# Eight transposes of a head's probabilities, placed singly behind the matmuls of a product

### What does this kernel compute?

```python
SEQ = 4096; D_MODEL = 1024; N_MEM = 256; MEM_HEADS = 4; MEM_HEAD_DIM = 128

h = rms_norm(x, pre_norm[i])
proj = h @ w_in[m][j]
p = proj[..., :pm]
gate = proj[..., pm:pm + BRANCH_W]
mq = proj[..., pm + BRANCH_W:]
mix = short_conv_mixer(p, conv_a[j])
mem_o = memory_cross_attention(mq, mem, mem_norm[i], w_mem_kv[i])
y = (jnp.concatenate([mix, mem_o], axis=-1) * jax.nn.silu(gate)) @ w_out[i]
x = x + rms_norm(y, post_norm[i])

def memory_cross_attention(q_p, mem, mem_g, w_kv):
    ...
    s = jnp.einsum('bthd,bmhd->bhtm', q, k).astype(jnp.float32) * (MEM_HEAD_DIM ** -0.5)
    p = jax.nn.softmax(s, axis=-1)
    o = jnp.einsum('bhtm,bmhd->bthd', p.astype(v.dtype), v)
```

### Which lines change?

The function that turns a head's probabilities now issues one transpose at a time, chosen by an index. The product of the step behind which the row stood calls it behind each of its 12 matmuls, from the fifth on: eight matmuls are each followed by one transpose. The waits of the turn stand ahead of its first transpose, inside the product, and the semaphore that tells of the turn is raised by the last one, which follows the last matmul. The transposes themselves, their order and their data are as before.

```diff
+TURN_FROM = 4
...
-            def product(dst, left, right, first, last):
+            def product(dst, left, right, first, last, between=None):
                 (a, b), (c, d) = left, right
                 nc.tensor.matmul(dst, a, c, start=first, stop=False, skip_group_check=True)
+                if between:
+                    between(0)
                 nc.tensor.matmul(dst, a, d, start=False, stop=False, skip_group_check=True)
-                return nc.tensor.matmul(dst, b, c, start=False, stop=last, skip_group_check=True)
+                if between:
+                    between(1)
+                op = nc.tensor.matmul(dst, b, c, start=False, stop=last, skip_group_check=True)
+                if between:
+                    between(2)
+                return op
...
-            def multiply(p, r):
+            def multiply(p, r, turning=None):
...
-                    op = product(dst, w, y, k == tiles[0] and r in (R1, R5, R2), k == tiles[-1])
+                    op = product(dst, w, y, k == tiles[0] and r in (R1, R5, R2), k == tiles[-1],
+                                 None if turning is None else lambda j, k=k: turn(turning, 3 * k + j - TURN_FROM))
...
-            def turn(n):
-                pe.wait_ge(probs_done, (n + 1) * SUB)
-                if n:
-                    pe.wait_ge(mem_gated, n)
-                for s in range(SUB):
-                    for a in range(MT):
-                        op = nc.tensor.transpose(probs_t[:, a, s * P:(s + 1) * P], probs[:, n % 2, s, a * P:(a + 1) * P], ident[:])
-                op.then_inc(turned_done, 1)
+            def turn(n, j):
+
+                if not 0 <= j < SUB * MT:
+                    return
+                s, a = divmod(j, MT)
+                if j == 0:
+                    pe.wait_ge(probs_done, (n + 1) * SUB)
+                    if n:
+                        pe.wait_ge(mem_gated, n)
+                op = nc.tensor.transpose(probs_t[:, a, s * P:(s + 1) * P], probs[:, n % 2, s, a * P:(a + 1) * P], ident[:])
+                if j == SUB * MT - 1:
+                    op.then_inc(turned_done, 1)
...
-                    multiply(p, r)
+                    multiply(p, r, TURN_AT.index(step) if m + 1 == MACROS and step in TURN_AT else None)
...
-                            if step == TURN_AT[n]:
-                                turn(n)
```

### What did one profiled run look like?

One profiled execution on the slowest core, in us unless ns is written; L12 is line 12 of the kernel. 1 busy time (PEld: TensorE's weight loads), 2 busy tenths in 40 slices (PEclk: granted clock), 3 DMA queues, 4 the chain that ended last, 5 costly groups with the idle time before them and its releaser, 6 DMA issues. The chain is left out here.

```text
span 2186.3 us, 26536 instructions
## 1 busy us (share of the span) xinstructions
PE 2155.6 (99%) x9820; PEld 1784.4 (82%) x9820; DVE 1209.1 (55%) x1819; ACT 746.6 (34%) x1312; POOL 174.7 (8%) x285
## 2 busy tenths in 40 slices
PE   8999999999999999999999999999999899999998
PEld 7888888888888887888887878888887688888887
DVE  7668767533335353354345337575754655666665
ACT  5444333411221342221123233535441533333333
POOL 0000000000000000101000000101010111111110
PEclk9999999999999999999999999999999999999999
DMA  6897777677766778988877666656567766666665
GB/s 241 307 337 274 274 273 267 241 259 268 241 218 215 270 264 303 344 296 270 288 238 263 229 218 196 217 197 222 196 205 298 291 250 231 235 235 230 239 236 192
DMA packets 157103, 550.33 MB, mean 252 GB/s; under 512 B 18032, under 2 KB 18064, under 8 KB 153904
## 3 DMA queue, kind: packets, MB, share of 16 engines
q1 hardware_dynamic: 122048, 416.34, 54.1%
q0 software_dynamic: 34928, 132.30, 17.5%
HBM read 404.90 MB, written 143.67 MB: 251 GB/s over the span
## 5 line engine op out<-in xcount | busy, mean ns | idle before, releaser
L1709 PE MATMUL banks<-hop_hi,slots 128*128 128x512 f32 x2184 | 852.9, 391 | 6.9 <-DMA slots<-w_split 6.4
L1710 PE MATMUL banks<-hop_lo,slots 128*128 128x512 f32 x2184 | 850.3, 389 | 0.0
L1711 PE MATMUL banks<-hop_hi,slots 128*128 128x512 f32 x2184 | 850.0, 389 | 0.0
L1709 PEld LDWEIGHTS banks<-hop_hi,slots 128*128 128x128 f32 x2184 | 410.2, 188 | 95.5 <-DMA slots<-w_split 10.9
L1711 PEld LDWEIGHTS banks<-hop_hi,slots 128*128 128x128 f32 x2184 | 410.0, 188 | 85.5
L1710 PEld LDWEIGHTS banks<-hop_lo,slots 128*128 128x128 f32 x2184 | 410.2, 188 | 83.0
L1709 PE MATMUL banks<-hop_hi,out_slot 128*128 128x512 f32 x448 | 176.0, 393 | 2.5 <-issue 1.4
L1711 PE MATMUL banks<-hop_hi,out_slot 128*128 128x512 f32 x448 | 175.7, 392 | 0.0
L1710 PE MATMUL banks<-hop_lo,out_slot 128*128 128x512 f32 x448 | 175.7, 392 | 0.0
L1365 DVE TENSOR_TENSOR out_slot<-out_raws,out_slot 128x768 fp32r<-128x768 f32 x112 | 107.2, 957 | 100.9 <-ACT out_slot L945 100.9
L1422 DVE TENSOR_TENSOR u<-banks,u 128x512 f32<-128x512 f32 x54 | 37.3, 690 | 210.4 <-PE banks L1711 210.3
(11 more groups left out here) (186 smaller groups left out, 2583.2 us busy)
## 6 DMA issues: line engine op xcount, KB each, us to landing
slots<-w_split SPq DMA_DIRECT2D x406, 512.0 KB, 4.0
w_split<-slots SPq DMA_DIRECT2D x140, 512.0 KB, 3.6
mw_stream<-mw_kept SPq DMA_DIRECT2D x96, 512.0 KB, 4.5
out_raws<-g_kept POOLq DMA_DIRECT2D x60, 384.0 KB, 6.3
raws<-in_w_in SPq DMA_DIRECT2D x86, 256.0 KB, 4.5
x_in<-in_x_t SPq DMA_DIRECT2D x16, 1024.0 KB, 8.3
g_kept<-mix POOLq DMA_DIRECT2D x32, 512.0 KB, 6.7
x_res<-in_x POOLq DMA_DIRECT2D x32, 512.0 KB, 5.4
```

The lines of the kernel that those rows point to most:

```text
L1709: nc.tensor.matmul(dst, a, c, start=first, stop=False, skip_group_check=True)
L1710: nc.tensor.matmul(dst, a, d, start=False, stop=False, skip_group_check=True)
L1711: return nc.tensor.matmul(dst, b, c, start=False, stop=last, skip_group_check=True)
```

### What were the times without the change?

| what | us |
|---|---|
| time, median of 3 runs | 2189.12 (2188.83 to 2190.08) |
| span of the profiled execution | 2186.3 |
| PE busy (matmuls) | 2155.6 (99%) |
| PEld busy (weight loads, beside the matmuls) | 1784.4 (82%) |
| DVE busy | 1209.1 (55%) |
| ACT busy | 746.6 (34%) |
| DMA GB/s, mean | 252 |

### What happened to the run time?

The kernel now needs 0.66% more time.

The changed kernel takes 2204.97 us (median of 4 runs, 2201.11 to 2206.54) against 2189.6 us (2188.83 to 2191.66): 15.4 us more, a ratio of 1.0066 with a 95% interval of 1.0053 to 1.0078. It is slower, by less than 1%.

A forecast was written before the change was run, and what follows sets the result against it. TensorE was taken to bound the kernel where the change acts. Single transposes (+3.5 us) and the moved wait (+9 us) summed to +12.5 us, giving a forecast of 2201 us, between 2190 and 2209.

The forecast's parts named there:

- The two costs: In the heads' stretch: transposes standing singly instead of in a row, +3.5 us, and a wait that moves earlier, +9 us.
- TensorE bounds the stretch, so every addition counts in full: Where the change acts, TensorE is busy nearly without a gap; additions between products and waits inside them count in full.
- The moved wait costs 9 us: First transpose of each turn comes seven products (1.59 us) earlier with its waits; 14 heads' gate waits give +9 us.
- Single transposes cost more than a row: 3.5 us: Eight transposes per head: 0.895 us in a row, 1.01 singly; 0.11 us more per head, or +3.5 us.
- The delay that a transpose gives to its follower: In the row of turns: a transpose delays its follower, transpose or product, by 0.11 us; last transpose to product about 0.115.
- The other side: 512-column product hides the transpose's load: about 0.05 us each, not 0.11; time about 2183 us; faster 0.12.
- The sum, 12.5 us: Whole kernel: +3.5 us for single transposes and +9 us for the moved wait make +12.5 us.

### Why was the prediction right?

The forecast was 2201 us, 12 us slower; measured were 2205 us, 15.4 us slower, and a second set of runs gave 10.4 us between the medians. The two costs that it named are there and sum to nearly what the stretch of the heads grew by; that single transposes cost 3.5 us was twice too much, and what the first set has beyond the two costs it did not foresee.

The main cause is a wait that the change moves. The turn of a head waits until VectorE has gated the result of the head before, since one PSUM bank serves both. With the transposes behind the fifth matmul and its followers, this wait stands seven matmuls earlier, inside a product, while VectorE keeps its time: in the fourth head the gate ends 3.17 us behind the start of the last value matmul in both traces (1331.97 to 1335.14 before, 1333.66 to 1336.83 after). PE's waits on the gate went from 3 times, 0.6 us together, to 9 times, 9.5 us together. With the wait alone put there and the eight transposes left in their row, the stretch of the 32 heads took 358.4 us against 348.3 before and 360.1 with the change: 10.2 of its 11.8 us. The other way round, with single transposes but the four of the free bank first, so that the gate was awaited 1.4 us later, the stretch took 350.3 us and the whole kernel 2196.4 us against 2192.5 of the kernel before and 2202.9 with the change in that set. The granted clock was 1.00 over this stretch with and without the change, so no part of its growth is the clock.

Point by point:

- *TensorE bounds the stretch, so every addition counts in full.* Right: each idle microsecond came out in the stretch. With the wait alone the stretch grew by 10.2 us; with the change it grew by 11.8 us in both traces of it.
- *The moved wait costs 9 us.* Right in its mechanism and near in size. It was worked out from the trace of before by moving each first transpose 1.59 us ahead and comparing it with the end of the gate: three waits of 1.7 us, three of 1.0, three of 0.3. The trace after has idle times of 1.77 to 1.82 three times, of 0.93 three times and of 0.45 three times. The cost with the wait alone moved is 10.2 us. By the starts of its matmuls, the nine waits lose 10.2 us at their own steps (8.7 idle and about 0.165 each beside it, as 1.93 us lost where 1.77 is written), of which 1.1 us was lost before already, in three waits; that leaves 9.2, nearly the 9 of the forecast. The rest is a cost behind the waits that the forecast had at nothing: the matmul behind each wait comes about 0.08 us late, 0.7 us in all, and some 0.3 us lie in small steps elsewhere.
- *Single transposes cost more than a row: 3.5 us.* Right in direction, twice too large: 1.6 us, the stretch's 11.8 less the 10.2 of the wait, and 1.5 us by the steps of one head (0.942 us for eight single transposes, 0.895 for the row) times 32. The step that was mis-sized is the one from a matmul to a single transpose. It was taken as the 0.24 us seen at the head of one row; over the heads of the trace before it is 0.232 us in the mean, and with single transposes 0.23 (1304.99 to 1305.22), hardly more than from matmul to matmul. The delay that a transpose gives to its follower was right: 0.118 us for the pair above a lone matmul, against 0.115 taken. The forecast's own terms (0.24 + 0.115 - 0.2275, eight times, less 0.895) give 0.125 us a head and 4.0 in all, not the 0.11 and 3.5 written, so its sum would have been 13.0.
- *The other side: that a single transpose costs only 0.05 us, since its load hides under a 512-column matmul.* Its load does hide there. But the load of the matmul behind it begins only at 1305.22, with the transpose, and that matmul's record is 0.09 us longer than the others. The pair costs 0.118 us more than a lone matmul, not 0.05. That it is this load which holds the matmul back is read from the records; no run tested it. Read so, the row had one load hidden and eight steps of about 0.11, and eight single transposes have eight loads hidden and eight others laid open. The Trainium skill, page "TensorE: Matmul & The Clock Gate", section "LDWEIGHTS (loading the stationary operand)", gives a weight load its number of columns over 1.2 in ns, by estimate 107 for 128 columns. The steps of 0.110 us in the row and 0.118 for single transposes lie a little above that figure and so agree with the reading; the records of the loads themselves are longer, 0.14 us for a transpose's and 0.19 for a 512-column matmul's.
- *The sum, 12.5 us.* The stretch of the heads grew by 11.8 us. The median of the whole kernel grew by 15.4 us in the first set and by 10.4 in the second; what the first set has beyond it lies where the change does nothing, above all in the output stage. That stage took 486.4 and 490.2 us in two traces with the change and 484.7 with the free bank first; it took 482.1 with the wait alone moved, 481.0 behind a plain delay of 13.3 us in the kernel before, and 480.8 to 480.9 in three traces of that kernel. So it is not the later start as such. In the three long ones PE waits for ScalarE's `mix` (2.5, 3.7 and 2.0 us in all, no such row in the other five), in the two with the change also for VectorE's `out_slot` (0.9 and 2.4 us), and late in the stage the granted clock falls once in each to its lower level, for about 3 us, behind a wait of 2.0 to 2.4 us. In the first trace after, the fall alone costs 1.7 of the 5.5 us: eight matmuls come every 0.44 us in place of 0.2275. The three long traces also have ScalarE's longest waits for a transfer, `out_raws` from `g_kept`: 75 to 92 us over the stage, the longest single one 8.6 to 12.0, against 55 to 71 and at most 6.3 in the five others. That these lead to the waits of PE is not shown, and what makes the transfer late stays open. All three long traces have single transposes and the five others none, but the kernel before, too, spread from 2187.5 to 2208.2 us in the second set, and none of its long executions was traced. No experiment told the change's share from scatter.

### What carries over to other kernels?

Before instructions are moved ahead into a busy engine's stream, look at the waits that go with them: for each, take the end of the work waited for from the old trace and set it against the new place of the waiter. A wait with 0.6 us of idle time stood only 0.15 us behind its releaser in the tightest heads, and seven matmuls of advance turned it into 10 us. Where an output has two banks and only one is contested, write the free one first: that took 9.8 of the 11.8 us back here, though it did not make the kernel faster than it was. Putting short matmuls singly between long ones hid their own weight loads here and, by the records, laid open those of the long ones, so that nothing was gained; count the loads laid open too. And set a stage that the change does not touch beside several traces before its length is put down to the change.

### What did the runs show of the hardware?

- A transpose of 128x128 costs nearly the same in a row as between 512-column matmuls of other weights: 0.112 us (0.895 for eight) and 0.118 us.
- A PE wait costs more than the idle time in the profile: 1.93 us against 1.77, because a matmul's record of 0.39 us reaches 0.165 us past the 0.2275 at which the next one could start. The matmul behind it follows after 0.31 us in place of 0.23.
- In the output stage after the change PE stood idle for 1.96 us, and behind that the granted clock was at its lower level until about 2126 us: 512-column matmuls of 0.63 us records came every 0.43 us, where at full clock they come every 0.2275.
- The two parts add up to within 0.4 us: waits alone +10.2 us, single transposes with nearly no wait +2.0, both +11.8. The stretch repeated to 0.1 us over three traces without the change and to 0.06 over two with it, while whole executions differed by up to 20 us.
